# Who multiplies the factors of the decay products, and in how many instructions

## The chip, the cores and the metric

One core of one Trainium2 chip runs the whole program in one launch. The metric is device time in microseconds (us), from a timed run. The kernel before was timed three times: 1173.54, 1175.10 and 1176.44 us, median 1175.1 us. One further execution was recorded by the hardware profiler; it took 1172.67 us, of which 1170.8 us lie between its first and its last instruction.

## The reference, cut to what matters

The program computes a first transformer block and then two layers of a second kind (1024 features, 256 positions). In each of the two layers one part is a gated linear recurrence with 8 heads of 128 keys and 128 values:

```
S_t = diag(f_t) S_{t-1} + k_t v_t^T ;  o_t = S_t^T q_t
b = cumsum(log f);  decay[t, s] = exp(min(b_t - b_s, 0)) for s <= t
A[t, s] = sum_d q[t, d] * decay[t, s, d] * k[s, d]
o[t] = sum_s A[t, s] * v[s]      (plus what earlier chunks left in the state)
```

The decay depends on the pair (t, s) and on the feature d, so A is no plain matrix product. The kernel takes it apart by a binary tree over the positions: at the level with half-width `half`, the left half of each node holds keys and the right half queries. With m the boundary between the halves, decay[t, s, d] is exp(b_t - b_m) times exp(b_m - b_s). So each query is multiplied by its own factor and each key by its own, and the node's block of A is a plain matrix product of the two. The half-widths are 128, 64, 32, 16, 8, 4, 2 and 1, eight levels; a ninth product is the diagonal.

## The kernel before, in words

Everything runs on hand-written instruction streams, one for each engine, that meet at semaphores; the order on an engine is the order of its code, and each engine runs its own stream strictly in that order. Weights come from HBM piece by piece and are split into a high and a low part (ScalarE L921, VectorE L1282), and TensorE multiplies them (`project`, L553 to L564). Between such projections lies, once in each layer, the stage that this case is about.

The stage has 8 units, u = 0 to 7. A unit is one pair of heads (u // 2) and four of the eight levels (the even unit has the half-widths 128, 64, 32, 16; the odd one 8, 4, 2, 1). For each unit:

- `decays(u)` on TensorE: four pairs of matmuls (L847, L848), each into one of two banks of PSUM. ScalarE takes the exponential of each (L1239) into `HZ[u % 2]`, a buffer in `arena` of 4 levels x 2 heads x 256 positions. TensorE may reuse a bank only when ScalarE has left it (semaphore `hg_e`), so the two take turns.
- `factors(u)`: `halves` multiplies each level of `HZ` by the keys (`HKT`) in the left halves, L468, and by the queries (`HQT`) in the right halves, L469, in place. Each of the two instructions has 256 elements in a partition. VectorE does the levels i = 0, 1, 2, GpSimd the level i = 3 (`POOL_LEVEL`), so VectorE issues six and GpSimd two for each unit. VectorE then signals `hg_z`, GpSimd `hg_zp`.
- `products(u)` on TensorE: the small matmuls of the tree's nodes (L862, L866, L869, L877). An even unit has 30, an odd one 80 (each is two in the profile). They wait for `hg_z`, `hg_zp`, and for `hg_cp` of the unit before.
- `keep(u)` on VectorE: copies the results out of PSUM (L1704, L1707, L1712, and masked copies L1701) and signals `hg_cp`.

TensorE's order is decays(0), then for each u: decays(u+1), products(u). VectorE's is factors(0), factors(1), keep(0), factors(2), keep(1) and so on: factors(u) stands ahead of keep(u-1), and products(u) waits for both. ScalarE's exponentials of unit u wait for the products of unit u-2, since there are two buffers `HZ`. After products(7) TensorE goes on with the projection `hgg1`, and VectorE with keep(7) and then the split of weights.

GpSimd otherwise clears a part of `arena` at the start of the stage (L510) and issues a few DMAs.

Of the kernel before, what the change touches and what calls it, by code (L numbers as in the profile page):

```python
# [11 lines left out]
ALU = mybir.AluOpType  # L12
# [4 lines left out]
SEQ, DM = 256, 1024  # L17
# [149 lines left out]
class Signals:  # L167


    def __init__(self, new):  # L170
# [103 lines left out]
        self.hg_d = new("hg_d")  # L274
        self.hg_e = new("hg_e")
        self.hg_z = new("hg_z")
        self.hg_zp = new("hg_zp")
        self.hg_zero = new("hg_zero")
        self.hg_pr = new("hg_pr")
        self.hg_cp = new("hg_cp")  # L280
# [14 lines left out]

TURN1 = {"mem": (0, 0), "h": (4, 8), "ml": (8, 16), "mem2": (10, 20), "merged": (14, 28), "ffn": (18, 36), "end": (22, 44)}
TURN2 = {"x": (0, 0), "c": (4, 8), "mem2": (6, 11), "end": (10, 19)}
POOL_LEVEL = 3
UNITS = 8


def stack_kernel(nc, a, out):
# [16 lines left out]
    with ctx:  # L319
# [61 lines left out]
        s = Signals(lambda name: ctx.enter_context(nc.semaphore(name)))  # L381
# [68 lines left out]
        HZ = [ar(4096 + n * 2048, 4, 2, SEQ) for n in range(2)]  # L450
        HO, HSQ, HR = ar(4096, HG_H, SEQ), ar(6144, HG_H, SEQ), ar(0, HG_H, SEQ)
        HQT, HKT, HV, HGT = ar(14336, 8, SEQ), ar(10240, 8, SEQ), ar(12288, NB, DM), ar(8192, 8, SEQ)
# [8 lines left out]
        def halves(mul, u, i):  # L461

            l = 4 * (u % 2) + i
            half = P if l == 0 else HALVES[l - 1]
            heads = slice(u // 2 * 2, u // 2 * 2 + 2)
            z, q, k = (x.rearrange("p h t -> p (h t)").rearrange("p (n s x) -> p n s x", s=2, x=half)
                       for x in (HZ[u % 2][:, i, :, :], HQT[:, heads, :], HKT[:, heads, :]))
            mul(z[:, :, 0, :], z[:, :, 0, :], k[:, :, 0, :], ALU.mult)  # L468
            return mul(z[:, :, 1, :], z[:, :, 1, :], q[:, :, 1, :], ALU.mult)  # L469

        block = ctx.enter_context(nc.Block())

# [20 lines left out]
        @block.gpsimd  # L493
        def _(pool):
            pool.wait_ge(s.mem_in, 32)
            pool.dma_start(TREE_IN[:, :], a["tree"]).then_inc(s.tree_in, 16)
            pool.dma_start(rowbias[:, 0:4], a["ml_b_i"].to_broadcast([P, 4])).then_inc(s.rows_in, 16)
            pool.dma_start(rowbias[:, 4:8], a["ml_b_f"].to_broadcast([P, 4])).then_inc(s.rows_in, 16)
            pool.dma_start(gout[:, :], a["ml_g_out"].rearrange("l h d -> l (h d)").to_broadcast([P, 512])).then_inc(s.rows_in, 16)
            for b in range(NB):  # L500
                pool.dma_start(posi[:, b:b + 1], a["positions_2"][0, b * P:(b + 1) * P].rearrange("(p c) -> p c", c=1)).then_inc(s.rows_in, 16)
            mem2 = a["mem_2"][0].rearrange("(b p) d -> p b d", p=P)
            pool.wait_ge(s.ml_s, 1)
            pool.dma_start(MEM2_AT[None], mem2).then_inc(s.mem2_in, 16)
            for L in range(LAYERS):
                if L + 1 < LAYERS:
                    pool.wait_ge(*(stage(8, None) if L == 0 else stage(STAGES2, L - 1)))
                    pool.dma_start(MEM2_AT[L], mem2).then_inc(s.mem2_in, 16)
                pool.wait_ge(s.hg_lt, L + 1)
                nc.gpsimd.memset(arena[:, 0:3584], 0.0).then_inc(s.hg_zero, 1)  # L510
                for u in range(UNITS):

                    pool.wait_ge(s.hg_e, 32 * L + 4 * u + 4)
                    pool.wait_ge(s.hg_x, L + 1)
                    last = halves(nc.gpsimd.tensor_tensor, u, POOL_LEVEL)
                    last.then_inc(s.hg_zp, 1)
                pool.wait_ge(s.hg_o, 4 * L + 4)
                pool.dma_start(LNG[:, :], a["ln_g_2"][L:L + 1, :].to_broadcast([P, DM])).then_inc(s.ln_in, 16)
                pool.dma_start(LNB[:, :], a["ln_b_2"][L:L + 1, :].to_broadcast([P, DM])).then_inc(s.ln_in, 16)
# [3 lines left out]
        def _(pe):  # L523
# [91 lines left out]
            for v in range(3):  # L615
                last = nc.tensor.transpose(mix[:, 0, v * 8:(v + 1) * 8], STG8[:, v * P:(v + 1) * P], ident[0:8, 0:8])
# [23 lines left out]
            for j in range(8):  # L640
                for b in range(NB):
                    last = nc.tensor.transpose(mix[:, j // 2, (j % 2) * SEQ + b * P:(j % 2) * SEQ + (b + 1) * P], QK[:, (j // 4) * 8 + b * 4 + j % 4, :], ident)
# [10 lines left out]
            for grp, more in enumerate((("mlq", "mlk"), ("mlv", "mlo"))):  # L653
# [4 lines left out]
                for hh in range(4):  # L658
                    h = 4 * grp + hh
                    rows = slice(64 * (h % 2), 64 * (h % 2) + 64)  # L660
                    q, k = SBQK[rows, h // 2, :], SBQK[rows, 4 + h // 2, :]
                    mm(mix[:, hh, 0:SEQ], k[:, 0:P], q, start=True, stop=False, skip_group_check=True)
                    last = mm(mix[:, hh, SEQ:TRI], k[:, P:SEQ], q[:, P:SEQ], start=False, stop=False, skip_group_check=True)
# [3 lines left out]
                for hh in range(4):  # L667
# [3 lines left out]
                    last = mm(mix[:, hh, SEQ:TRI], cst("suffix"), SBB[:, hh, SEQ:TRI], start=False, stop=True, skip_group_check=True)  # L671
# [24 lines left out]
            for h in range(ML_H):  # L696
                last = mm(mix[:, h // 2, (h % 2) * SEQ:(h % 2 + 1) * SEQ], pick[0:4, h, :], ROWS[0][0:4, :], start=True, stop=True)
# [4 lines left out]
            for h in range(ML_H):  # L702
                mm(mix[:, h, 0:SEQ], CV[:, 4 + h, 0:P], CV[:, h, :], start=True, stop=True)
                last = mm(mix[:, h, SEQ:TRI], CV[:, 4 + h, P:SEQ], CV[:, h, P:SEQ], start=True, stop=True)
# [4 lines left out]
            for h in range(ML_H):  # L709
                for b in range(NB):  # L710
                    o = mix[:, h, b * SEQ:b * SEQ + ML_D + 1]
                    last = mm(o, MLW[:, h, b * P:(b + 1) * P], MLV[:, 0, h, :], start=True, stop=b == 0)
                    if b:
                        last = mm(o, MLW[:, h, SEQ:TRI], MLV[:, 1, h, :], start=False, stop=True)
# [33 lines left out]
            def layer(L):  # L748
# [49 lines left out]
                for n, src in enumerate((LQ, LK)):  # L798
                    for h in range(MLA_H):
                        if n and h % 2 == 0:  # L800
                            pe.wait_ge(s.mla_tk, 8 * L + h // 2 + 1)
                        for b in range(NB):
                            last = nc.tensor.transpose(mix[0:QK_D, h // 2, (h % 2) * SEQ + b * P:(h % 2) * SEQ + (b + 1) * P], src[:, b, h, :], ident)
# [3 lines left out]
                for grp, more in enumerate(("hgf1", "hgg0")):  # L807
# [4 lines left out]
                    for hh in range(4):  # L812
                        q, k = LQT[0:QK_D, 4 * grp + hh, :], LKT[0:QK_D, 4 * grp + hh, :]
                        mm(mix[:, hh, 0:P], q[:, 0:P], k[:, 0:P], start=True, stop=True)
                        last = mm(mix[:, hh, P:TRI], q[:, P:SEQ], k, start=True, stop=True)
# [3 lines left out]
                    for hh in range(4):  # L819
                        for c in range(3):  # L820
                            last = nc.tensor.transpose(mix[:, hh, c * P:(c + 1) * P], LS[:, hh, c * P:(c + 1) * P], ident)
# [10 lines left out]
                for j in range(HG_H):  # L832
                    for b in range(NB):
                        last = nc.tensor.transpose(mix[:, 2 * b + j // 4, (j % 4) * P:(j % 4 + 1) * P], HF[:, j, b * P:(b + 1) * P], ident)
# [15 lines left out]
                def products(u):  # L850

                    pair, four = u // 2, u % 2
                    pe.wait_ge(s.hg_z, 8 * L + u + 1)
                    pe.wait_ge(s.hg_zp, 8 * L + u + 1)
                    if u:
                        pe.wait_ge(s.hg_cp, 8 * L + u)
                    Z = HZ[u % 2]
                    for hd in range(2):
                        h = 2 * pair + hd
                        if four == 0:  # L860
                            z = Z[:, 0, hd, :]
                            last = mm(mix[:, 2, hd * P:(hd + 1) * P], z[:, 0:P], z[:, P:SEQ], start=True, stop=True)  # L862
                            for b in range(NB):
                                z = Z[:, 1, hd, b * P:(b + 1) * P]
                                at = SEQ + (2 * hd + b) * 64
                                mm(mix[0:64, 2, at:at + 64], z[:, 0:64], z[:, 64:P], start=True, stop=True)  # L866
                                z, at = Z[:, 2, hd, b * P:(b + 1) * P], (2 * hd + b) * 32
                                for n in range(2):
                                    mm(mix[64 * n:64 * n + 32, 3, at:at + 32], z[:, 64 * n:64 * n + 32], z[:, 64 * n + 32:64 * n + 64], start=True, stop=True)  # L869
                        for l in ((3,) if four == 0 else (4, 5, 6, 7, 8)):  # L870
                            zk, zq = (Z[:, l % 4, hd, :],) * 2 if l < 8 else (HKT[:, h, :], HQT[:, h, :])
                            at_bank, at = (3, P) if l == 3 else (2, (l - 4) * P) if l < 8 else (3, 0)
                            at += hd * 64
                            for b in range(NB):
                                for j in range(4):
                                    t = slice(b * P + 32 * j, b * P + 32 * j + 32)
                                    last = mm(mix[32 * j:32 * j + 32, at_bank, at + 32 * b:at + 32 * b + 32], zk[:, t], zq[:, t], start=True, stop=True)  # L877
                    last.then_inc(s.hg_pr, 1)
# [8 lines left out]
                for h in range(HG_H):  # L887
                    o = mix[:, h // 2, (h % 2) * SEQ:(h % 2 + 1) * SEQ]
                    mm(o, HV[:, 0, h * P:(h + 1) * P], AT[:, h, 0:SEQ], start=True, stop=False)
                    last = mm(o[:, P:SEQ], HV[:, 1, h * P:(h + 1) * P], AT[:, h, SEQ:TRI], start=False, stop=True)  # L890
# [380 lines left out]
        def _(dve):  # L1271
            tt, ts, stt = nc.vector.tensor_tensor, nc.vector.tensor_scalar, nc.vector.scalar_tensor_tensor
# [107 lines left out]
            posf, ang, k = stat[:, 128:130], stat[:, 130:162], stat[:, 162:194]  # L1380
            link(copy(posf, posi[:, :]))
            for b in range(NB):
                last = ts(ang[:, b * 16:(b + 1) * 16], cst("inv"), posf[:, b:b + 1], None, ALU.mult)
# [189 lines left out]
            def layer(L):  # L1573
# [111 lines left out]
                def factors(u):  # L1685

                    dve.wait_ge(s.hg_e, 32 * L + 4 * u + 4)
                    for i in range(4):
                        if i != POOL_LEVEL:
                            last = halves(tt, u, i)  # L1690
                    last.then_inc(s.hg_z, 1)

                def keep(u):
# [111 lines left out]
```

## Time and profile before

| | |
|---|---|
| timed runs | 1173.54, 1175.10, 1176.44 us (median 1175.1) |
| profiled execution | 1172.67 us |
| its span, first to last instruction | 1170.8 us |
| mean granted clock of TensorE | 0.959 of full speed |
| TensorE matmuls, busy | 1073.8 us, 92% |
| VectorE, busy | 732.4 us, 63%, 1098 instructions |
| ScalarE, busy | 655.3 us, 56%, 920 instructions |
| GpSimd, busy | 43.3 us, 4%, 50 instructions |
| the stage in the first layer | 726.60 to 779.65 us, 53.05 us |
| the stage in the second layer | 1049.85 to 1099.68 us, 49.83 us |

The stage's two windows begin at the first L847 and end at the first matmul of `hgg1`. TensorE's busy time counts matmuls that overlap in a pipeline and is modelled at its end, so a high share says that TensorE is seldom without work, not that it is at its peak.

### The profile page before, as it was taken

The numbers are of one execution on the slowest core, as the hardware profiler recorded it, in microseconds if no ns is written. First come the engines' busy times: TensorE is split into PE (matmuls) and PEld (weight loads), VectorE is DVE, ScalarE is ACT, GpSimd is POOL, SyncE is SP. The second block draws the span as 40 slices with busy tenths as digits, with TensorE's granted clock in tenths as the row PEclk, the third lists the DMA queues.
The fourth block names the chain that finished last, engine by engine and source line by source line (L and its number), as shares of the span: only waits on it lengthen the run. The fifth ranks groups of instructions, "written<-read, shape, count | busy, mean of one in ns | idle before, by whom it ended". The sixth has DMA issues, their size and how long they took to land.

```text
span 1170.8 us, 19137 instructions
## 1 busy us (share of the span) xinstructions
PE 1073.8 (92%) x8070; PEld 949.4 (81%) x8070; DVE 732.4 (63%) x1098; ACT 655.3 (56%) x920; POOL 43.3 (4%) x50
## 2 busy tenths in 40 slices
PE   5899999999989999998999987888999999887886
PEld 4698887888779999888989976576899899765765
DVE  3575577876456787654556556865765555567754
ACT  4766556554355565533656578327456555783361
POOL 1000000000000000000000001310000000013100
PEclk8999999999999999998999998879999999999898
DMA  9462443566554555663545424013565363340130
GB/s 327 151 200 88 128 162 100 168 220 195 155 187 148 194 172 189 209 191 115 175 124 172 132 102 144 3 38 115 174 202 160 107 202 114 112 144 2 54 111 36
DMA packets 97688, 167.53 MB, mean 143 GB/s; under 512 B 7032, under 2 KB 32514, under 8 KB 97346
## 3 DMA queue, kind: packets, MB, share of 16 engines
q1 hardware_dynamic: 95216, 158.13, 42.0%
q0 software_dynamic: 1472, 5.51, 1.3%
q10 hardware_dynamic: 914, 2.67, 0.6%
q8 instruction: 63, 1.03, 0.4%
q14 instruction: 23, 0.19, 0.0%
HBM read 165.23 MB, written 1.05 MB: 142 GB/s over the span
## 4 chain that ended last, share of the span: by engine, by line
PE 78%; DVE 10%; ACT 8%; issue 3%; DMA 1%; ACTq 0%; DVEq 0%
PE proj L553 11%; PE proj L554 11%; PE proj L555 11%; PE proj L562 11%; PE proj L563 10%; PE proj L564 10%; ACT whi L921 1%; DVE wlo L1282 1%; PE mix L847 1%; PE mix L575 1%; DVE arena L468 1%; DVE arena L469 1%; PE mix L583 1%; PE mix L877 1%; ACT arena L1239 1%
## 5 line engine op out<-in xcount | busy, mean ns | idle before, releaser
L1282 DVE TENSOR_TENSOR wlo<-raw,whi 128x1024 fp32r<-128x1024 f32 (+3 forms) x303 | 354.9, 1203 | 194.0 <-ACT whi L921 193.2
L921 ACT ACTIVATE whi<-raw 128x1024 fp32r<-128x1024 f32 (+3 forms) x303 | 305.6, 1041 | 220.7 <-PE proj L555 102.2
L553 PE MATMUL proj<-act_hi,whi 128*128 128x256 f32 x1056 | 304.2, 288 | 7.8 <-DVE wlo L1282 4.2
L554 PE MATMUL proj<-act_lo,whi 128*128 128x256 f32 x1056 | 301.8, 286 | 0.0
L555 PE MATMUL proj<-act_hi,wlo 128*128 128x256 f32 x1056 | 301.7, 286 | 0.0
L553 PEld LDWEIGHTS proj<-act_hi,whi 128*128 128x128 f32 x1056 | 205.8, 195 | 9.2 <-DVE wlo L1282 4.4
L554 PEld LDWEIGHTS proj<-act_lo,whi 128*128 128x128 f32 x1056 | 205.8, 195 | 0.2
L555 PEld LDWEIGHTS proj<-act_hi,wlo 128*128 128x128 f32 x1056 | 205.7, 195 | 0.0
L562 PE MATMUL proj<-whi,y_hi 128*128 128x512 f32 (+1 forms) x352 | 142.0, 403 | 16.3 <-issue 8.1
L563 PE MATMUL proj<-wlo,y_hi 128*128 128x512 f32 (+1 forms) x352 | 139.3, 396 | 0.0
L564 PE MATMUL proj<-whi,y_lo 128*128 128x512 f32 (+1 forms) x352 | 139.2, 395 | 0.0
L562 PE MATMUL proj<-whi,act_hi 128*128 128x512 f32 (+2 forms) x304 | 119.0, 391 | 4.3 <-DVE act_lo L1301 2.7
L563 PE MATMUL proj<-wlo,act_hi 128*128 128x512 f32 (+2 forms) x304 | 116.9, 384 | 0.0
L564 PE MATMUL proj<-whi,act_lo 128*128 128x512 f32 (+2 forms) x304 | 116.8, 384 | 0.0
L562 PEld LDWEIGHTS proj<-whi,y_hi 128*128 128x128 f32 x352 | 68.2, 194 | 33.0 <-issue 9.7
L564 PEld LDWEIGHTS proj<-whi,y_lo 128*128 128x128 f32 x352 | 68.0, 193 | 14.5
L563 PEld LDWEIGHTS proj<-wlo,y_hi 128*128 128x128 f32 x352 | 68.4, 194 | 13.9 <-issue 0.5
L562 PEld LDWEIGHTS proj<-whi,act_hi 128*128 128x128 f32 x304 | 58.9, 194 | 16.2 <-DVE act_lo L1301 2.9
L932 ACT ACTIVATE arena<-proj 128x1024 f32<-128x1024 f32 (+2 forms) x48 | 48.0, 999 | 41.4 <-PE proj L555 26.6
L564 PEld LDWEIGHTS proj<-whi,act_lo 128*128 128x128 f32 x304 | 58.7, 193 | 10.5
L563 PEld LDWEIGHTS proj<-wlo,act_hi 128*128 128x128 f32 x304 | 58.9, 194 | 10.0
L1239 ACT ACTIVATE arena<-mix 128x512 f32<-128x512 f32 x64 | 35.9, 596 | 53.0 <-PE mix L848 52.7
(337 smaller groups left out, 1276.3 us busy)
## 6 DMA issues: line engine op xcount, KB each, us to landing
raw<-in_w_in SPq DMA_DIRECT2D x144, 512.0 KB, 4.4
raw<-in_w_up SPq DMA_DIRECT2D x88, 256.0 KB, 3.8
raw<-in_w_out SPq DMA_DIRECT2D x32, 512.0 KB, 4.5
raw<-in_w_down SPq DMA_DIRECT2D x22, 512.0 KB, 5.3
raw<-in_w_mem_kv SPq DMA_DIRECT2D x8, 512.0 KB, 9.3
raw<-in_w_mem_k SPq DMA_DIRECT2D x8, 512.0 KB, 4.1
raw<-in_w_o SPq DMA_DIRECT2D x8, 512.0 KB, 3.9
raw<-in_w_mem_v SPq DMA_DIRECT2D x8, 512.0 KB, 3.8
```

The source lines that it names most:

```text
L468: mul(z[:, :, 0, :], z[:, :, 0, :], k[:, :, 0, :], ALU.mult)
L469: return mul(z[:, :, 1, :], z[:, :, 1, :], q[:, :, 1, :], ALU.mult)
L553: mm(o, wh[:, i, wc], hi[:, k0 + i, :], start=begin and j % 2 == 0, stop=False, skip_group_check=True)
L554: mm(o, wh[:, i, wc], lo[:, k0 + i, :], start=False, stop=False, skip_group_check=True)
L555: last = mm(o, wl[:, i, wc], hi[:, k0 + i, :], start=False, stop=end, skip_group_check=True)
L562: mm(o, hi[:, k0 + i, tb], wh[:, i, :], start=begin, stop=False)
L563: mm(o, hi[:, k0 + i, tb], wl[:, i, :], start=False, stop=False)
L564: last = mm(o, lo[:, k0 + i, tb], wh[:, i, :], start=False, stop=end)
L921: fn(whi[c % SPLIT][:, 0:w], raw[c % SLOTS][:, 0:w], ACT.Copy).then_inc(s.w_hi, 1)
L932: fn(dst, src, func).then_inc(out_of(name, L)[0], 1)
L1239: fn(HZ[u % 2][:, :, i // 2, (i % 2) * P:(i % 2 + 1) * P], mix[:, i % 2, :].rearrange("p (l t) -> p l t", l=4), ACT.Exp).then_inc(s.hg_e, 1)
L1282: tt(wlo[c % SPLIT][:, 0:w], raw[c % SLOTS][:, 0:w], f32(whi[c % SPLIT][:, 0:w]), ALU.subtract).then_inc(s.w_lo, 1)
```

## The change

`halves` now issues one multiplication instead of two. The level of `HZ` is read as it lies, 512 elements; the second operand is one access pattern that begins in `HKT` and steps, inside each node, from the left half of the keys to the right half of the queries (`q.offset - k.offset + half`). VectorE does all four levels. GpSimd's loop, its semaphore `hg_zp` and TensorE's wait for it are gone.

```diff
-POOL_LEVEL = 3
...
-            z, q, k = (x.rearrange("p h t -> p (h t)").rearrange("p (n s x) -> p n s x", s=2, x=half)
-                       for x in (HZ[u % 2][:, i, :, :], HQT[:, heads, :], HKT[:, heads, :]))
-            mul(z[:, :, 0, :], z[:, :, 0, :], k[:, :, 0, :], ALU.mult)
-            return mul(z[:, :, 1, :], z[:, :, 1, :], q[:, :, 1, :], ALU.mult)
+            z = HZ[u % 2][:, i, :, :].rearrange("p h t -> p (h t)").rearrange("p (n s x) -> p n s x", s=2, x=half)
+            k, q = HKT[:, heads, :], HQT[:, heads, :]
+            kq = bass.AP(tensor=k.tensor, offset=k.offset, ap=[k.ap[0], [2 * half, SEQ // half], [q.offset - k.offset + half, 2], [1, half]])
+            return mul(z, z, kq, ALU.mult)
...
-                for u in range(UNITS):
-
-                    pool.wait_ge(s.hg_e, 32 * L + 4 * u + 4)
-                    pool.wait_ge(s.hg_x, L + 1)
-                    last = halves(nc.gpsimd.tensor_tensor, u, POOL_LEVEL)
-                    last.then_inc(s.hg_zp, 1)
...
                     pe.wait_ge(s.hg_z, 8 * L + u + 1)
-                    pe.wait_ge(s.hg_zp, 8 * L + u + 1)
...
                     for i in range(4):
-                        if i != POOL_LEVEL:
-                            last = halves(tt, u, i)
+                        last = halves(tt, u, i)
                     last.then_inc(s.hg_z, 1)
```

VectorE in the first layer before, from the end of factors(1) over keep(0) and factors(2) to keep(1) (out<-in, then the output's shape; what the instruction waits for):

```order
L469 TENSOR_TENSOR arena<-arena 128x128x2
L1704 COPY arena<-mix 128x2x128 [waits hg_pr,hg_zero]
L1707 COPY arena<-mix 64x2x64 x2
L1712 COPY arena<-mix 32x2x32 x4
L1701 COPY_PREDICATED arena<-const,mix 128x128
L468 TENSOR_TENSOR arena<-arena 128x2x128 [waits hg_e]
L469 TENSOR_TENSOR arena<-arena 128x2x128
L468 TENSOR_TENSOR arena<-arena 128x4x64
L469 TENSOR_TENSOR arena<-arena 128x4x64
L468 TENSOR_TENSOR arena<-arena 128x8x32
L469 TENSOR_TENSOR arena<-arena 128x8x32
L1701 COPY_PREDICATED arena<-const,mix 128x128 [waits hg_pr]
```

Unit 2 begins where the exponentials of its four tiles are waited for (`hg_e`), and keep(1) follows. The same stretch of VectorE now, where L467 is the one multiplication of `halves` and L1694, L1697, L1702 and L1691 are keep's lines:

```order
L467 TENSOR_TENSOR arena<-arena 128x512 x3
L1694 COPY arena<-mix 128x2x128 [waits hg_pr,hg_zero]
L1697 COPY arena<-mix 64x2x64 x2
L1702 COPY arena<-mix 32x2x32 x4
L1691 COPY_PREDICATED arena<-const,mix 128x128
L467 TENSOR_TENSOR arena<-arena 128x512 [waits hg_e]
L467 TENSOR_TENSOR arena<-arena 128x512 x3
L1691 COPY_PREDICATED arena<-const,mix 128x128 [waits hg_pr]
```

Four multiplications of 512 elements stand where six of 256 stood; keep's place behind them, and what is waited for, are as they were.

TensorE in the first layer before, from the last decays(2) over products(1) and decays(3) to the start of products(2):

```order
L848 MATMUL mix<-tree_r,y_lo 128x512
L877 MATMUL mix<-arena 32x32 [waits hg_cp,hg_zp,hg_z]
L877 MATMUL mix<-arena 32x32 x79
L847 MATMUL mix<-tree_r,y_hi 128x512 [waits hg_e]
L848 MATMUL mix<-tree_r,y_lo 128x512
L862 MATMUL mix<-arena 128x128 [waits hg_cp,hg_zp,hg_z]
```

All three semaphores stand at each unit's first product. The same places of TensorE now (L839 and L840 are the decays, L868 and L853 the products):

```order
L840 MATMUL mix<-tree_r,y_lo 128x512
L868 MATMUL mix<-arena 32x32 [waits hg_cp,hg_z]
L868 MATMUL mix<-arena 32x32 x79
L839 MATMUL mix<-tree_r,y_hi 128x512 [waits hg_e]
L840 MATMUL mix<-tree_r,y_lo 128x512
L853 MATMUL mix<-arena 128x128 [waits hg_cp,hg_z]
```

No matmul has moved; the first product of each unit has lost its wait for GpSimd.

## Rows read from the trace of the kernel before

**Rows 1.** The page's chain that ended last, shares of the span by engine.
```profile
PE 78%; DVE 10%; ACT 8%; issue 3%; DMA 1%; ACTq 0%; DVEq 0%
```

**Rows 2.** The stage in both layers: window, length, busy (count) by engine, clock, DMA.
```profile
726.60:779.65 53.05, 44.38 (x944) 30.08 (x944) 35.77 (x95) 19.02 (x33) 14.71 (x16) 0.79 0.05 16
1049.85:1099.68 49.83, 39.67 (x944) 27.01 (x944) 36.90 (x95) 18.77 (x33) 15.20 (x16) 0.91 0.05 18
```

**Rows 3.** TensorE's waits, first layer's stage: waiting <- waited for, us, times, longest.
```profile
PE mix L862 <- DVE arena L1701: 4.3, 3, 1.5
PE mix L877 <- DVE arena L1701: 2.0, 1, 2.0
PE mix L862 <- DVE arena L469: 1.2, 1, 1.2
```

**Rows 4.** TensorE's waits, second layer's stage.
```profile
PE mix L877 <- DVE arena L1701: 2.9, 3, 2.0
...
PE mix L848 <- issue: 1.7, 1, 1.7
PE mix L877 <- issue: 1.6, 1, 1.6
PE mix L862 <- DVE arena L1701: 1.1, 1, 1.1
PE mix L862 <- DVE arena L469: 0.8, 1, 0.8
```

**Rows 5.** Timeline around unit 2, first layer: start, length, instruction [idle before <- releaser].
```profile
740.83 0.42 DVE L468 TENSOR_TENSOR arena<-arena 128x256 f32<-128x256 f32 x1 [1.30 <-ACT arena L1239]
740.87 0.97 POOL L468 TENSOR_TENSOR arena<-arena 128x256 f32<-128x256 f32 x1 [4.64 <-ACT arena L1239]
741.17 0.95 DVE L469 TENSOR_TENSOR arena<-arena 128x256 f32<-128x256 f32 x1
...
743.89 0.40 PE L848 MATMUL mix<-tree_r,y_lo 128*128 128x512 f32 x1
743.92 1.63 DVE L1701 COPY_PREDICATED arena<-const,mix 128x128 f32<-128x128 uint32 x5
...
745.70 0.46 PE L862 MATMUL mix<-arena 128*128 128x128 f32 x2 [1.42 <-DVE arena L1701]
```

**Rows 6.** VectorE's group of 512 elements from SBUF: line, shape, count, busy us, mean ns.
```profile
L1739 DVE TENSOR_TENSOR arena<-arena 128x512 f32<-128x512 f32 x8 | 5.5, 692 | 0.3
```

**Rows 7.** VectorE's timeline, just before the first stage: two runs of four back to back.
```profile
719.53 4.63 DVE L1282 TENSOR_TENSOR wlo<-raw,whi 128x1024 fp32r<-128x1024 f32 x4 [0.17 <-ACT whi L921]
724.08 2.48 DVE L1682 TENSOR_TENSOR y_lo<-mix,y_hi 128x512 fp32r<-128x512 f32 x4
```

**Rows 8.** Timeline of unit 0, first layer: VectorE's first and last of six, TensorE's products.
```profile
731.33 0.99 DVE L468 TENSOR_TENSOR arena<-arena 128x256 f32<-128x256 f32 x1 [4.78 <-ACT arena L1239]
...
734.14 0.41 DVE L469 TENSOR_TENSOR arena<-arena 128x256 f32<-128x256 f32 x1
...
734.60 0.49 PE L862 MATMUL mix<-arena 128*128 128x128 f32 x2 [1.17 <-DVE arena L469]
```

**Rows 9.** Timeline, first layer: keep(2) on VectorE, decays(4) on TensorE.
```profile
748.96 0.42 DVE L1704 COPY arena<-mix 128x256 f32<-128x256 f32 x1 [0.52 <-PE mix L877]
...
749.40 0.63 PE L848 MATMUL mix<-tree_r,y_lo 128*128 128x512 f32 x1
```

**Rows 10.** Timeline, second layer: units 3, 6 and 7 on VectorE, unit 3 on TensorE.
```profile
1070.03 0.42 DVE L468 TENSOR_TENSOR arena<-arena 128x256 f32<-128x256 f32 x1 [1.23 <-ACT arena L1239]
...
1073.35 0.41 DVE L1704 COPY arena<-mix 128x256 f32<-128x256 f32 x1
...
1075.24 1.57 PE L877 MATMUL mix<-arena 128*32 128x32 f32 x160 [0.59 <-DVE arena L1701]
...
1087.61 0.43 DVE L468 TENSOR_TENSOR arena<-arena 128x256 f32<-128x256 f32 x1 [0.52 <-ACT arena L1239]
...
1090.72 1.64 DVE L1701 COPY_PREDICATED arena<-const,mix 128x128 f32<-128x128 uint32 x5
```

More of the change, by code:

```diff
@@ L276, in __init__ @@
         self.hg_z = new("hg_z")
-        self.hg_zp = new("hg_zp")
         self.hg_zero = new("hg_zero")
```

## The prediction, written before the result

> **What bounds the kernel now.** I read the page first. Its chain of waits ends on TensorE for 78% of the span and on VectorE for 10% [rows 1]. The change touches nothing outside the stage of the recurrence, so I cut that stage out in both layers with the view of windows: 53.05 and 49.83 us, in which TensorE is busy 44.38 and 39.67 us with the same 944 matmuls, and VectorE 35.77 and 36.90 us [rows 2]. No engine is full there; the stage is a ring of waits. After it come projections on TensorE, which start when the last unit's products end, so what the stage gains reaches the end of the program.
>
> Next, TensorE's waits inside the two windows. In the first layer it waits 4.3 us in three waits before L862 for L1701 (the products of the even units 2, 4 and 6 for keep of the unit before), 1.2 us for L469 (unit 0 for its factors), and 2.0 us before the last unit for keep(6) [rows 3]. In the second layer the same waits are 1.1, 0.8, and 2.9 us in three; it also has two pauses, 1.7 and 1.6 us, that no engine ended ("issue") [rows 4].
>
> The timeline shows the ring. Unit 2 of the first layer: VectorE starts its six multiplications at 740.83, when ScalarE's exponentials are there, and starts keep(1) at 743.92. So the six hold it 3.09 us. keep(1) takes 1.63 us, and only then, at 745.70, TensorE starts the products, after 1.42 us of waiting; its own work ahead of them was over by 743.89 + 0.40 [rows 5]. What shortens the six shortens the ring, up to those 1.42 us.
>
> **The change part by part.** *Two instructions become one.* One multiplication of 512 elements from SBUF lasts 692 ns [rows 6]. What counts is the spacing: four of 512 elements back to back take 2.48 us, so (2.48 - 0.69) / 3 = 0.60 us apart; four of 1024 take 4.63, (4.63 - 1.22) / 3 = 1.13 us apart, the last being 1.22 us long by the same sort [rows 7]. The factors of a unit become 4 x 0.60 = 2.40 us from the first start to the next instruction.
>
> *GpSimd's two multiplications move to VectorE.* Its level is inside those four. What goes with it is a disturbance: VectorE's first multiplication of unit 2 lasts 0.42 us, the next, while GpSimd's of 0.97 us runs, lasts 0.95 us [rows 5]. Two of the six are stretched in this way in every unit; four at about 0.34 apart and two at about 0.88 make the 3.09 us. With GpSimd idle in the window, none is. The price of moving GpSimd's work over is thus paid by what it stops disturbing. The bounds of the spacing: from below 0.60, since an operand that jumps is not read faster than one that lies in a row; from above 1.13, as for twice the elements, if it were read at half rate. I take 0.60: the row of 512 elements is the nearest.
>
> *The new second operand* jumps between the tile of keys and that of queries in each node. The rows show no such read. At a half-width of 1, run by GpSimd until now, every element comes from the other tile than the one before. The Trainium skill, "SBUF — State Buffer", Specifications (TRN2), speaks against this: SBUF wants at least two hits in a 16-byte line, and each crossing to a new line costs. By that rule only the level of half-width 1 would be slow, in odd units. If it is read at half rate, those four last 2.40 + 0.53 = 2.93 us (0.53 is 1.13 - 0.60), and the gain that follows below would be 0.2 us less at unit 3 of the second layer (3.32 - 2.93 = 0.39 instead of 0.59) and some 0.3 less at unit 7, half a microsecond in all. No run here shows it yet.
>
> *TensorE's wait for GpSimd* goes. It cost nothing: in unit 2 GpSimd's pair, at 0.97 us each from 740.87, is over by 742.9, before VectorE's keep starts [rows 5].
>
> *Sum, first layer.* Unit 0: the six begin at 731.33, the last begins at 734.14 and ends at 734.55, TensorE follows at 734.60 [rows 8]. Now 3 x 0.60 + 0.69 = 2.49 us, so 733.82: 0.73 us, within the 1.17 us of waiting there. Units 2, 4 and 6: 3.09 - 2.40 = 0.69 each, below their waits (4.3 / 3 = 1.4), so nothing else is late yet; the next limit is decays of the following unit. Odd units: nothing. keep(2) waited 0.52 us for TensorE after factors(3) were done [rows 9], and keep(6) likewise, which is the 2.0 us. Sum 0.73 + 3 x 0.69 = 2.80 us.
>
> *Sum, second layer.* Its pauses on TensorE let VectorE catch up at units 2 and 4, where no wait is left to shorten. Unit 0: 0.72, below its 0.8. Unit 3: VectorE's six hold it from 1070.03 to 1073.35, 3.32 us; 0.92 could go, but TensorE waited only 0.59 [rows 10], so 0.59. Unit 5: the three waits of 2.9 us less 2.0 and 0.59 leave 0.3. Unit 6: 1090.72 - 1087.61 = 3.11, so 0.70, below its 1.1. Unit 7 keeps unit 6's lead and adds next to nothing. Sum 0.72 + 0.59 + 0.30 + 0.70 = 2.3 us.
>
> Together 5.1 us. The profiled execution took 1172.67 us, so 1167.6; it lies 2.4 us below the median of the timed runs, from which 1175.1 - 5.1 = 1170.0 us is the prediction.
>
> **The rivals.** *The first layer's clock rises too.* The windows show 0.79 of full speed in the first layer and 0.91 in the second [rows 2]; a decay matmul that takes 0.40 us at the high level [rows 5] takes 0.63 us in the middle of the first layer's stage, after TensorE had waited in unit 2 [rows 9]. The same 944 matmuls are busy 44.38 - 39.67 = 4.7 us longer there. If shorter waits keep the first layer at the upper level, 5.1 + 4.7 = 9.8 us go: 1165.3. For it: fewer idle stretches. Against it: the second layer has pauses as long as the first's and does not fall, so idle time alone does not decide.
>
> *The gain is eaten on TensorE.* Either the second layer falls to the first's clock (+4.7) or pauses like the second layer's 1.7 + 1.6 = 3.3 us appear in the first as well, once its products follow faster. Then 0.4 to 1.8 us are left: 1173.3 to 1174.7. For it: the pauses fall among the bursts of tiny products, which the change packs closer. Against it: they come at fixed places of TensorE's program, which the change does not lengthen.
>
> *The two-tile read is slow at every level: slower than before.* Place: the four multiplications of every unit. At the 1.13 us spacing they hold VectorE 4.52 us instead of 3.09, and the even units of the first layer lose 1.43 each, 5.7 us; in the second layer, where the odd units wait for VectorE too, about seven units lose some 1.2 to 1.4, about 9 us. That is 1175.1 + 14.7, about 1190 us. It turns from gain to loss at a spacing of 3.09 / 4 = 0.77 us. Against it: even units have runs of 16 elements and more on either side, which no row shows to be slow. The same rival covers the case that the stretched multiplications were not GpSimd's doing: then two of the four stay some 0.5 us longer, 3.5 us against 3.09, and the kernel is about 3 us slower.
>
> **How the numbers follow.** Forecast as summed, a chance of 0.62, own range 1168 to 1172. Clock rises: 0.12. Eaten on TensorE: 0.17. Slow reads or no relief: 0.09. A measurement of this kernel can tell about 0.3%, 3.5 us, from no change. Of the forecast's 0.62, 0.55 gains over 3.5 us and 0.07 less (the slow half-width of 1, and the runs' own scatter of 1.5 us); with the clock's 0.12, faster is 0.67. Of the eaten case 0.15 is no change and 0.02 slower; no change is 0.22, slower 0.11. The range goes from the clock's 1165.3 to the upper end of the eaten case, 1174.7, and leaves out the slow reads and little else.
>
> **What would show it.** Right: VectorE's 64 multiplications in the stage at 0.69 us each, 0.60 apart, none near 1 us; factors of a unit in 2.4 us; GpSimd without multiplications; TensorE's three waits before L862's products in the first layer at 0.7 us instead of 1.4; both windows some 2 to 3 us shorter. Wrong: multiplications longer than 0.8 us at any level (slow read), matmul busy time in either window moved by more than 2 us (the clock), or new waits marked "issue" in the first layer (eaten). If the windows shrink as summed and the whole does not, something behind the stage took it back, which the waits of the projections after it would show.

## The result, and the profile after

The changed kernel takes 1165.0 us (median of 4 runs, 1161.75 to 1165.99), the kernel before 1174.4 us beside it (1173.54 to 1176.44): a ratio of 0.9913, 95% interval 0.9889 to 0.9937. The medians are 9.4 us apart; by the interval the gain is 7 to 13 us. The forecast was 5.1 us; the measured time lies 0.3 us below the range. In the profiled executions 1172.67 became 1161.75 us, 10.9 less; the second is the quickest of the four, so the profile shows somewhat more than the medians.

The two windows of the stage after, cut at the same instructions as in [rows 2] and with the same columns (window, its length, busy time and count of TensorE's matmuls, of its weight loads, of VectorE, ScalarE and GpSimd, then the mean granted clock, the DMA engines' share and GB/s):

```profile
726.10:770.99 44.89, 38.51 (x945) 25.75 (x945) 31.71 (x79) 18.76 (x33) 0.00 (x0) 0.95 0.07 23
1040.38:1088.83 48.45, 40.47 (x945) 27.74 (x945) 31.73 (x79) 18.98 (x33) 0.00 (x0) 0.89 0.05 19
```

The first window lost 8.2 us, where 2.8 were forecast, and the second 1.4, where 2.3 were. In the first, the mean granted clock rose from 0.79 to 0.95 of full speed, and the same matmuls are busy 5.9 us less. TensorE's waits in it answer to [rows 3]; L1691 is keep's line (it was L1701), L467 the factors' (L468 and L469), L1230 ScalarE's exponentials (L1239). The last line below is from the kernel before:

```profile
PE mix L853 <- DVE arena L1691: 2.2, 3, 0.7
PE mix L868 <- DVE arena L1691: 2.0, 1, 2.0
PE mix L839 <- ACT arena L1230: 1.7, 6, 0.3
PE mix L853 <- DVE arena L467: 0.4, 1, 0.4
...
PE mix L847 <- ACT arena L1239: 1.1, 4, 0.3
```

The waits for VectorE fell from 4.3 to 2.2 and from 1.2 to 0.4 us, together 2.9: that is the forecast's 2.80 to a tenth. But the waits for ScalarE grew from 1.1 to 1.7 us, as they also do below where the clock is raised and VectorE's work left as it was. So TensorE's waits fell by 2.3 us in all, and with the 5.9 us of shorter matmuls that is the 8.2: the waits are less than a third of what the first window lost. Unit 2 on the timeline, beside [rows 5]:

```profile
739.60 2.50 DVE L467 TENSOR_TENSOR arena<-arena 128x512 f32<-128x512 f32 x4 [1.39 <-ACT arena L1230]
742.02 1.64 DVE L1691 COPY_PREDICATED arena<-const,mix 128x128 f32<-128x128 uint32 x5
743.73 2.63 DVE L467 TENSOR_TENSOR arena<-arena 128x512 f32<-128x512 f32 x4
...
743.81 0.46 PE L853 MATMUL mix<-arena 128*128 128x128 f32 x2 [0.74 <-DVE arena L1691]
```

The four hold VectorE from 739.60 to 742.02, 2.42 us, where six held it 3.09. The odd unit's four (743.73) take 0.13 us longer than the even unit's.

### The profile page after: what moved, and what is told of

Read it like the earlier page. It is cut to its first block, busy times and chain, and to the rows that moved or that the text cites. A ratio compares the mean times of both kernels' runs of the same rounds, so it can differ in the third digit from the quotient of the medians.

```text
span 1160.0 us, 19053 instructions
## 1 busy us (share of the span) xinstructions
PE 1064.5 (92%) x8070; PEld 941.9 (81%) x8070; DVE 722.7 (62%) x1066; ACT 654.9 (56%) x920; POOL 13.2 (1%) x18
## 4 chain that ended last, share of the span: by engine, by line
PE 78%; DVE 9%; ACT 9%; issue 3%; DMA 1%; ACTq 1%; DVEq 0%
PE proj L545 11%; PE proj L546 11%; PE proj L547 11%; PE proj L554 11%; PE proj L556 10%; PE proj L555 10%; ACT whi L912 2%; DVE wlo L1273 1%; DVE arena L467 1%; PE mix L839 1%; PE mix L567 1%; ACT arena L1230 1%; PE mix L575 1%; PE mix L868 1%; DMA raw<-in_w_mem_kv 1%
## 5 line engine op out<-in xcount | busy, mean ns | idle before, releaser
L1230 ACT ACTIVATE arena<-mix 128x512 f32<-128x512 f32 x64 | 35.9, 596 | 46.6 <-PE mix L840 46.4
```

Source lines behind the costliest of these rows:

```text
L1230: fn(HZ[u % 2][:, :, i // 2, (i % 2) * P:(i % 2 + 1) * P], mix[:, i % 2, :].rearrange("p (l t) -> p l t", l=4), ACT.Exp).then_inc(s.hg_e, 1)
```

## The experiments

All times are medians, and each ratio is to runs of the kernel before on the same chip. Every window below is cut at the same two instructions. Theory A is that TensorE's shorter waits are themselves what kept the clock up in the first layer; its rivals, B to E, are named in the expectations.

**The waits put back.** The changed kernel with two further multiplications in each unit, so that VectorE is late by as much as before:

```diff
                     dve.wait_ge(s.hg_e, 32 * L + 4 * u + 4)
+                    for k in range(2):
+                        tt((y_hi, y_lo)[u % 2][:, 12 + k, :], HKT[:, k, :], HQT[:, k, :], ALU.mult)
                     for i in range(4):
```

> The changed kernel, but VectorE first does two further multiplications of 256 elements into an unused place in every unit, 2 x 0.335 = 0.67 us, so that a unit's factors hold it 2.40 + 0.67 = 3.07 us, as before the change (3.09). GpSimd stays silent. Theory A (the shorter waits of TensorE hold its granted clock up in the first layer, and that is the 5 us beyond the forecast): TensorE's waits in the first layer are back at 1.4 us, the clock falls there as before (mean near 0.8), the first window is near 52.5 us and the whole near 1174 us. Theory B (it is GpSimd's silence, or chance, that holds the clock up): the clock stays at 0.95, the first window grows by 2.8 us only, to 47.7, and the whole is near 1170 us.

Measured: 1173.4 us, ratio 1.0002 (0.9990 to 1.0014). Its windows and, behind them, its first layer's waits before even units:

```profile
726.92:779.78 52.86, 44.27 (x945) 30.02 (x945) 36.59 (x95) 19.07 (x33) 0.00 (x0) 0.79 0.06 20
1050.04:1100.85 50.81, 40.88 (x944) 27.96 (x944) 36.70 (x95) 18.88 (x33) 0.00 (x0) 0.87 0.05 19
```

```profile
PE mix L853 <- DVE arena L1693: 4.3, 3, 1.4
```

Theory A as stated: 0.67 us more in each unit brings the whole 9 us back, clock included, although GpSimd is silent (its column is 0). So it is not GpSimd's silence that holds the clock up, which was theory B.

**The waits left, but filled.** The kernel before, with useless matmuls in the waits of the first layer (`fill` issues them into the PSUM bank of `hgg1`, which is not yet in use):

```diff
+                    if L == 0 and four == 0:
+                        fill(5)
                     pe.wait_ge(s.hg_z, 8 * L + u + 1)
```

> The kernel before, but in the first layer TensorE does five extra matmuls of 512 columns (0.23 us apart at the high level, 1.1 us) into an unused bank just ahead of the products of each even unit, where it otherwise waits 1.2 to 1.4 us. VectorE and GpSimd do what they did. Theory A: the granted clock stays up in the first layer, the first window shrinks by the 4.7 us that its matmuls took longer there, to about 48.5 us, and the whole is near 1169.5 us although no wait is shorter. Theory B: the clock is as before, the window stays at 53 us, and the whole at 1174.4 us or above.

Measured: 1173.3 us, ratio 0.9999 (0.9990 to 1.0008). Its windows and, behind them, its first layer's waits before even units:

```profile
725.78:774.30 48.52, 43.84 (x964) 30.28 (x964) 35.85 (x95) 18.80 (x33) 14.74 (x16) 0.92 0.05 18
1044.53:1099.30 54.77, 44.84 (x944) 31.02 (x945) 36.82 (x95) 18.90 (x33) 15.18 (x16) 0.78 0.05 18
```

```profile
PE mix L872 <- DVE arena L1711: 0.9, 3, 0.3
```

Half of theory A held to the tenth: the first window is 48.52 us at 0.92, though VectorE and GpSimd did what they had done, GpSimd's multiplications included. But the whole, for which 1169.5 us was expected, did not move. In the profile the second window, in which nothing was changed, took 54.77 us at 0.78; the two profiles of the kernel before have 49.83 at 0.91 and 52.43 at 0.85 there. So the next two kernels filled the second layer's waits as well, or alone (`if four == 0`, `if L == 1 and four == 0`):

> The kernel before with the five extra matmuls ahead of the products of each even unit in both layers, not in the first alone. In the second layer units 2 and 4 do not wait for VectorE, so there the five cost up to 1.1 us each. Theory A in both layers: the first window is near 48.5 us again, the second near 50 us with a clock above 0.9 instead of the 54.8 us at 0.78 that it had when only the first was filled, and the whole near 1169 us. Rival E (what the first layer's clock gains, the second gives back, whatever is done in it): the second window stays near 54 us, the whole near 1173.5 us.

> The kernel before with the five extra matmuls ahead of the products of each even unit in the second layer alone. Theory A: the first window is 53 us at 0.79 as in the kernel before, the second has a clock above 0.9 and, with up to 2.2 us of added work, lies near 50 us; the whole near 1173 us. Rival E (the two layers' clocks balance each other): the second window's clock is not above that of the kernel before, 0.85 to 0.91, and the whole is 1 to 2 us longer.

Measured: both filled, 1169.8 us, ratio 0.9959 (0.9947 to 0.9971); the second alone, 1175.9 us, 1.0015 (1.0002 to 1.0027). The windows of the first of the two, then those of the second:

```profile
727.76:776.29 48.53, 43.88 (x965) 30.48 (x965) 35.83 (x95) 18.78 (x33) 14.48 (x16) 0.92 0.07 26
1046.30:1097.83 51.53, 43.83 (x965) 30.57 (x965) 36.62 (x95) 18.78 (x33) 15.16 (x16) 0.93 0.05 18
```

```profile
727.24:780.22 52.98, 44.25 (x944) 30.00 (x944) 35.79 (x95) 18.98 (x33) 14.75 (x16) 0.79 0.06 20
1050.46:1103.40 52.94, 45.19 (x964) 31.89 (x964) 37.09 (x95) 18.89 (x33) 15.40 (x16) 0.89 0.06 20
```

With both filled, both windows stand above 0.9 and the kernel before is 4.8 us faster with 40 more matmuls in it (1 - 0.9959 of 1174). Rival E falls for that kernel. With the second alone, theory A missed: a clock above 0.9, a window near 50 us and 1173 us were expected, and 0.89, 52.94 and 1175.9 came. Those are rival E's figures. But the first window is as it was without (52.98 at 0.79), so nothing was given back between the layers there; the clock of the second layer stayed within what it is without (0.85 and 0.91), and the added work was lost. So filled waits raised the clock each time in the first layer, and not each time in the second.

**Which half of the change.** GpSimd multiplies nothing, but each level is still two multiplications (`halves` as before, no `POOL_LEVEL`):

> GpSimd multiplies nothing, but a level is still two multiplications of 256 elements: eight in a unit, 8 x 0.335 = 2.68 us against 3.09 before and 2.40 with the merge. The waits become shorter by 0.41 us in each even unit, some 1.7 us in the first layer and 1.5 in the second. Theory A: waits of 1.0 us are between the two kernels, so the clock of the first layer may hold (whole near 1167 us) or not (1171 us). Theory B (GpSimd's silence): the clock holds as in the changed kernel, near 1167 us. If the eight are not 0.335 us apart, the removal of GpSimd's work is not what took the stretching away.

Measured: 1167.0 us, ratio 0.9956 (0.9941 to 0.9972). Two of its eight in unit 2, and its windows:

```profile
740.00 0.42 DVE L466 TENSOR_TENSOR arena<-arena 128x256 f32<-128x256 f32 x1 [1.40 <-ACT arena L1230]
740.34 0.42 DVE L467 TENSOR_TENSOR arena<-arena 128x256 f32<-128x256 f32 x1
...
742.69 1.31 DVE L1691 COPY_PREDICATED arena<-const,mix 128x128 f32<-128x128 uint32 x4
```

```profile
726.20:773.28 47.08, 39.52 (x945) 26.72 (x945) 33.06 (x111) 18.74 (x33) 0.00 (x0) 0.90 0.06 20
1042.10:1092.53 50.43, 42.85 (x945) 29.17 (x945) 33.27 (x111) 19.00 (x33) 0.00 (x0) 0.84 0.05 17
```

Eight take 742.69 - 740.00 = 2.69 us, none is stretched, and the first layer's clock (0.90) lies between the two kernels, as the factors' time does. The gain without the merge is 3 to 7 us by the interval, of the 7 to 13 us of the whole change: some half of it comes from taking GpSimd out, and which half is the larger is not shown.

**GpSimd's disturbance by itself.** The changed kernel, and GpSimd multiplies into an unused place beside it:

```diff
+                    for k in range(2):
+                        last = nc.gpsimd.tensor_tensor((y_hi, y_lo)[u % 2][:, 12 + k, :], HKT[:, k, :], HQT[:, k, :], ALU.mult)
+                    last.then_inc(s.hg_zp, 1)
...
                     pe.wait_ge(s.hg_z, 8 * L + u + 1)
+                    pe.wait_ge(s.hg_zp, 8 * L + u + 1)
```

> The changed kernel, and GpSimd still does two multiplications of 256 elements in every unit, of keys and queries into an unused place, for which the products wait as before. If GpSimd's multiplications are what stretched VectorE's, two of VectorE's four are stretched by about 0.5 us each, a unit's factors hold it about 3.4 us, longer than before the change, and the whole is at or above 1175 us. If they are not, VectorE's four stay at 2.40 us and the whole at 1165 us.

Measured: 1180.4 us, ratio 1.0061 (1.0041 to 1.0082). VectorE's four of unit 2, and the windows:

```profile
744.55 3.57 DVE L468 TENSOR_TENSOR arena<-arena 128x512 f32<-128x512 f32 x4 [2.34 <-ACT arena L1239]
748.05 1.63 DVE L1700 COPY_PREDICATED arena<-const,mix 128x128 f32<-128x128 uint32 x5
```

```profile
727.65:786.23 58.58, 49.00 (x945) 33.09 (x945) 37.86 (x79) 19.11 (x33) 15.42 (x16) 0.70 0.04 14
1054.72:1111.58 56.86, 47.48 (x944) 31.98 (x944) 39.40 (x79) 19.22 (x33) 17.61 (x16) 0.74 0.04 16
```

The four hold VectorE 3.50 us instead of 2.42. GpSimd's work stretches VectorE's by about 1 us in an even unit, and the clock follows the longer waits downwards, to 0.70 and 0.74. (The profiled execution was the slowest of six, 1184.7 us, so these two are the lower end for this kernel.)

**Is one profile enough?** Both kernels were profiled once more.

> The kernel before once more, for a second profile of it. Theory A (its waits of 1.2 to 1.4 us let the clock fall in the first layer's stage): first window near 53 us at a mean clock near 0.79 again. Theory C (the clock in a stage hangs on the moment at which the program reaches it): first window as likely some us shorter, with a higher clock. The whole near 1173.5 us either way.

> The changed kernel once more, for further times and a second profile. Theory A (shorter waits hold the clock up in the first layer) expects the first window near 45 us at a mean clock near 0.95 again, and the whole near 1165 us. Theory C (the clock of each stage is a matter of where the program happens to stand, and one profile says little) expects windows that differ from the first profile's 44.89 and 48.45 by several us, one longer and the other shorter, with the sum of the two nearer to constant.

Measured: before, 1172.5 us, ratio to other runs of itself 1.0004 (0.9991 to 1.0018); after, 1164.3 us, 0.9920 (0.9905 to 0.9935). Windows of before, then of after:

```profile
726.26:779.33 53.07, 44.41 (x945) 30.06 (x945) 35.78 (x95) 19.04 (x33) 14.72 (x16) 0.79 0.06 21
1049.73:1102.16 52.43, 42.71 (x945) 28.87 (x945) 37.04 (x95) 19.02 (x33) 14.98 (x16) 0.85 0.05 20
```

```profile
725.17:770.06 44.89, 38.52 (x944) 25.72 (x944) 31.71 (x79) 18.78 (x33) 0.00 (x0) 0.95 0.05 16
1039.37:1090.66 51.29, 43.08 (x945) 29.52 (x945) 31.72 (x79) 19.20 (x33) 0.00 (x0) 0.83 0.06 21
```

The first window repeats to 0.03 us in either kernel, clock included. All of these reach the stage at the same moment, within 1.5 us, so the repeats alone do not tell theory A from theory C; but the kernel with the waits put back also reaches it then (726.92) and has the low clock, so the moment alone does not decide. The second window does not repeat: 49.83 and 52.43 before, 48.45 and 51.29 after. Theory C holds there as far as the spread goes; the two means differ by 1.3 us.

**A later start.** Eight extra matmuls ahead of the first layer's transposes (`if L == 0: fill(8)`), in both kernels:

> The kernel before, with eight extra matmuls of 512 columns (8 x 0.23 = 1.8 us) in front of the first layer's transposes, where TensorE comes straight from a projection: the stage is reached 1.8 us later, everything in it is as before. Theory A: first window near 53 us, clock near 0.79, the whole 1.8 us longer, near 1175.5 us. Theory C: the first window changes by 2 us or more, and the whole with it, perhaps below 1173 us in spite of the added work.

> The changed kernel with the same eight matmuls at the same place. Theory A: first window near 45 us, clock near 0.95, the whole near 1167 us, so that the distance to the kernel before with the same eight matmuls stays near 9 us. Theory C: the first window is longer than 47 us and the distance shrinks towards the 5.1 us of the waits.

Measured: before with them 1171.2 us, 0.9983 (0.9967 to 0.9999); after with them 1166.1 us, 0.9948 (0.9930 to 0.9967). The windows of before with them, those of after with them, and the line of before's waits ahead of the stage:

```profile
726.99:775.82 48.83, 40.30 (x945) 27.13 (x945) 36.47 (x95) 18.88 (x33) 14.93 (x16) 0.88 0.06 22
1044.35:1096.77 52.42, 41.65 (x945) 28.51 (x945) 37.17 (x95) 18.91 (x33) 15.16 (x16) 0.86 0.05 17
```

```profile
726.41:771.64 45.23, 38.61 (x945) 26.34 (x945) 31.65 (x79) 18.55 (x33) 0.00 (x0) 0.93 0.07 24
1041.98:1092.42 50.44, 41.63 (x945) 28.36 (x945) 31.62 (x79) 19.09 (x33) 0.00 (x0) 0.87 0.05 19
```

```profile
PE mix L856 <- DVE y_lo L1691: 3.2, 1, 3.2
```

For the kernel before these are theory C's figures, not theory A's: the first window changed by 4.2 us, and the whole went below 1173. For the changed kernel the window is theory A's (45.23 at 0.93), but the two kernels are 5.1 us apart, not 9. The stage did not begin 1.8 us later, however: TensorE had a wait there (4.9 us ahead of the first decay in the kernel after and in both profiles of before), and the eight went into it, which left 3.2. So this is no test of the moment at which the stage begins. Read afterwards, it fits that less idling, here ahead of the stage, goes with a higher clock in it, 0.88 for 0.79; nothing separates the wait ahead of the stage from the waits inside.

**The clock held high in both kernels.** 16 extra matmuls in the wait ahead of the stage, 3 ahead of even units' products, 6 ahead of unit 7's, in both layers:

```diff
+                fill(16)
                 pe.wait_ge(s.hg_ll, 4 * L + 4)
...
+                    fill(3 if four == 0 else 6 if u == UNITS - 1 else 0)
                     pe.wait_ge(s.hg_z, 8 * L + u + 1)
```

> The kernel before with extra matmuls of 512 columns into an unused bank, in both layers: 16 where TensorE waits 4.9 us ahead of the stage, 3 (0.7 us at the high level) ahead of the products of each even unit, 6 ahead of those of unit 7, where it waits 2 us. VectorE and GpSimd do what they did. They are meant to hold the clock at its high level in both windows. If they do, the windows are those of the waits alone: near 46.5 and 47.7 us, the whole near 1165 us.

> The changed kernel with the same extra matmuls at the same places. If the clock is high throughout, the windows are near 43.7 and 45.4 us and the whole near 1160 us. Theory A: with the clock equal in both, the change is worth only the waits that were summed, so this kernel is 5.1 us (4 to 6) faster than the kernel before with the same extra matmuls. Rival D: the waits were mis-sized and the clock has little to do with it; then the difference is the same 9 us as without the extra matmuls.

> The changed kernel with the 16 extra matmuls ahead of the stage only. If the low clock of the first decays (0.63 instead of 0.40 us) comes from the 4.9 us wait ahead of them, each window begins 1.2 us faster, and the whole is near 1162.5 us; if later falls of the clock also become rarer, lower still. If not, 1165 us.

Measured: before with all of them 1165.7 us, 0.9937 (0.9924 to 0.9949); after with all 1163.2 us, 0.9910 (0.9896 to 0.9924); after with the 16 alone 1161.9 us, 0.9904 (0.9889 to 0.9920). Windows of the three, in this order:

```profile
726.54:774.03 47.49, 40.87 (x962) 28.11 (x962) 36.21 (x95) 18.33 (x33) 14.94 (x16) 1.00 0.06 23
1043.13:1092.59 49.46, 42.50 (x963) 28.82 (x963) 35.88 (x95) 18.65 (x33) 14.69 (x16) 0.97 0.06 21
```

```profile
727.51:773.24 45.73, 40.63 (x962) 28.10 (x962) 31.85 (x79) 18.34 (x33) 0.00 (x0) 1.00 0.06 23
1042.57:1092.12 49.55, 42.22 (x963) 29.37 (x963) 31.84 (x79) 18.44 (x33) 0.00 (x0) 0.97 0.05 16
```

```profile
725.36:770.08 44.72, 36.54 (x945) 24.84 (x945) 31.73 (x79) 18.33 (x33) 0.00 (x0) 1.00 0.05 17
1039.48:1088.31 48.83, 38.74 (x945) 26.73 (x945) 31.73 (x79) 18.58 (x33) 0.00 (x0) 0.93 0.06 20
```

With the clock at 1.00 in the first layer of all three, the change is worth 47.49 - 45.73 = 1.76 us there with the same extra matmuls in both, and 2.77 us if the changed kernel has the 16 alone; the waits' sum was 2.80. (The three ahead of even units may overshoot the shorter waits of the changed kernel.) Rival D falls: the kernels are 2.4 us apart, not 9. Theory A's own figure is not met either: 2.4 us, or 3.7 against the one with the 16 alone, not 5.1. In the second layer the windows are equal to 0.6 us. There the changed kernel has pauses of TensorE that no engine ended, 4.2 us in its second window against 2.0 in that of before (the second line):

```profile
PE mix L877 <- issue: 4.2, 2, 2.1
...
PE mix L886 <- issue: 2.0, 1, 2.0
```

With the clock high such a pause, 1.9 to 2.4 us, also stands in the first layer of each kernel of this group, where neither kernel has one without the extra matmuls. So the clock of 1.00 with the 16 (44.72 us) gains little on 0.95 without them (44.89): the matmuls are busy 2.0 us less, and TensorE idles 1.8 us more.

A last kernel, after with the 16 and the 6:

> The changed kernel with the 16 extra matmuls ahead of the stage and the 6 ahead of the products of unit 7, but none ahead of the even units, where three of them seemed to cost 1.0 us in the first layer. Expected: the first projection after the stage starts at the high clock in both layers, 0.8 us less each, so the whole about 1160 us; if pauses of instruction issue on TensorE take it back, 1162 us as with the 16 alone.

Measured: 1163.3 us, 0.9921 (0.9903 to 0.9938), no better than with the 16 alone, and above both figures that were expected. Its second window:

```profile
1040.99:1087.83 46.84, 39.51 (x950) 27.14 (x950) 31.79 (x79) 18.46 (x33) 0.00 (x0) 0.96 0.06 21
```

That window is the shortest of all, yet the whole did not follow; a pause of 1.6 us that no engine ended stands in the projection behind it. The 16 are the fastest version that was run, by 2 us over the changed kernel on the same chip, but the intervals overlap (0.9889 to 0.9920 and 0.9905 to 0.9935), so this lead is not shown.

## Why the prediction was wrong, point by point

- **The multiplications: right.** 0.60 us apart, none near 1 us; 2.42 us for an even unit's factors against 2.40. The even units' waits fell to 0.7 us each, as forecast.
- **GpSimd as the cause of the stretching: right**, shown by taking it away (2.69 us for eight) and by putting it back beside the four (3.50 us for 2.42).
- **The operand that alternates between two tiles: half right.** Even units do not feel it. The odd units' four take 2.63 us against 2.50: the last of them, at a half-width of 1, lasts 0.82 to 0.83 us, over the 0.8 that was named as a sign of a slow read. So the slow read exists and costs 0.13 us in a unit, where half rate would have cost 0.53. The Trainium skill's rule on 16-byte lines ("SBUF — State Buffer", Specifications (TRN2)) points the right way here; by the trace it is a small cost.
- **The sum of the first layer: right as a sum of waits for VectorE**, 2.9 us measured for 2.80. With the clock held equal the window became 1.8 to 2.8 us shorter.
- **The step that failed is the clock.** The sum was made at the clock of the profile before. That the first layer's clock would rise had been named, and priced: 4.7 us of matmul time, 1165.3 us for the whole, with a chance of 0.12. It is what happened in the first layer: 5.9 us of matmul time less, the sign (more than 2 us) that had been named for it. That the whole came to 1165.0 is partly luck, since the rival's other terms were off both ways: 2.3 us in the second layer where 1.4 came, nothing behind the first stage where 0.8 came. The argument against the rival was that the second layer has pauses as long and keeps its clock. That was one profile: the second layer fell to 0.85 in another profile of the same kernel. For the first layer the experiments show the link directly: the same waits bring the low clock back (0.79), the same waits filled with useless matmuls raise it (0.92), and longer ones lower it (0.70).
- **The second layer: too much was forecast.** 2.3 us were summed from one profile; two profiles of each kernel give 1.3 us between their means, with 2.6 and 2.8 us between the two of one kernel. TensorE idled there (window less busy matmuls) 10.2 and 9.7 us before, 8.0 and 8.2 after, so 1.8 us less in the mean; the clock took 0.6 back, as the same matmuls were busy that much longer. TensorE's waits there in the first profile after, and the line of before for ScalarE (last), which answer to [rows 4]:

```profile
PE mix L839 <- ACT arena L1230: 3.2, 7, 1.3
PE mix L868 <- DVE arena L1691: 2.0, 1, 2.0
PE mix L868 <- issue: 1.6, 1, 1.6
PE mix L853 <- DVE arena L1691: 0.7, 1, 0.7
PE mix L853 <- DVE arena L467: 0.4, 1, 0.4
...
PE mix L847 <- ACT arena L1239: 2.0, 6, 0.6
```

The waits for VectorE fell from 4.8 to 3.1 us, 1.7 where 2.3 were forecast, and those for ScalarE grew by 1.2. The pauses that no engine ended did not eat the gain here: they fell from 3.3 to 1.6 us (in the second profiles from 3.5 to 1.9). Only with the clock held high were they longer in the changed kernel, 4.2 us against 2.0; so the rival in which the gain is eaten on TensorE shows there, and not in the two kernels themselves.
- **The projection after the first stage** gained 0.8 us that was in no term: from the end of the first window to the start of the second 270.2 us became 269.4, and `hgg1` now begins at the high clock; its first matmul after, then before:

```profile
770.99 0.39 PE L545 MATMUL proj<-act_hi,whi 128*128 128x256 f32 x1
...
779.65 0.58 PE L553 MATMUL proj<-act_hi,whi 128*128 128x256 f32 x1
```

The changed kernel with the eight matmuls, whose `hgg1` begins with 0.58 us, takes 270.3 us there, which fits. But three kernels that begin with 0.58 as well take 268.5 to 268.8 (the eight multiplications, GpSimd's disturbance, the later start of before), so the clock at its start is not all that sets this stretch.

What stays open is why the second layer's clock differs between executions of one kernel and fell to 0.78 when only the first layer's waits were filled, and where the pauses without a releaser come from.

## What to carry to other kernels

A wait of TensorE in a stage of short bursts can cost twice: once as a wait, and again as slower matmuls while the clock is low. So read the granted clock of the stage first; where it is well below 1, price a shortened wait also by the matmul time at the other level, and do not set that aside on the strength of one profile: take a second one first. And do not split a stream of two-input multiplications between VectorE and GpSimd only because GpSimd is idle: here its two stretched VectorE's so much that doing all eight on VectorE was quicker (2.69 us for 3.09).

## What the runs showed of the hardware that was not expected

- Useless matmuls made the kernel before faster: 0.9937 (0.9924 to 0.9949) with 34 more in each layer; the clock of its first window went from 0.79 to 1.00, that of its second from 0.85 and 0.91 (two profiles) to 0.97. The 16 ahead of the stage also made the first decay start at the high level.

```profile
726.54 0.50 PE L855 MATMUL mix<-tree_r,y_hi 128*128 128x512 f32 x1 [1.24 <-DVE y_lo L1691]
```

- That matmul takes 0.80 us in the kernel before, behind a wait of 4.9 us:

```profile
726.61 0.80 PE L847 MATMUL mix<-tree_r,y_hi 128*128 128x512 f32 x1 [4.93 <-DVE y_lo L1682]
```

- A multiplication of 512 elements on VectorE whose second operand changes tile at every element took 0.82 to 0.83 us (the 16 at a half-width of 1), the others 0.68 to 0.69:

```profile
L467 DVE TENSOR_TENSOR arena<-arena x64: 681/685/833, 730.8 to 1083.4; 128x512 f32<-128x512 f32 x64
```
